# Routing before a mixture of experts: fp32 router on turned rows, and another order of cuts, ranks and gathered halves

## The diff under test

- The router's operand is the fp32 row tile itself, turned by TensorE half by half as the layer norm finishes it, and copied from PSUM to `xT_r` (ScalarE three halves, VectorE the last). The products are plain fp32, with 128 tokens as result rows and 8 experts as columns; nothing is cut or turned back.
- `hi` and `lo` of M+1 stand before the layer norm. `hi` of M+2 and M+3 stand after it, before the exponential of the gates; `lo` of M+2 before `gathered`, that of M+3 behind it.
- The number of runs is worked out right after Pm, and the slot ranks and gate weights behind `gathered` and the `lo` of M+3.
- The first expert product waits for the first gathered half alone, the fifth chunk for the second.

```diff
 # ScalarE
             transposed_hi(6)
             hi()
             root_table(1)
+            hi()
             norm_root(2, 0)
+            for n in range(3):
+                if n == 2:
+                    norm_root(2, 1)
+                act.wait_ge(xr_ps, n + 1)
+                act.activation(xT_r[:, n // 2, 512 * (n % 2):512 * (n % 2) + 512], ps[:, 4 + n, :], ACT.Copy).then_inc(xr_act, 1)
             hi()
-            norm_root(2, 1)
-            transposed_hi(7)
+            hi()
             act.wait_ge(rt_dve, 1)
...
             gathered()
-            hi()
-            hi()
             act.wait_ge(rt_dve, 4)
 # VectorE
             lo()
+            lo()
             layer_norm(2, residual(2))
-            transposed_lo(7)
-            lo()
+            dve.wait_ge(xr_ps, 4)
+            dve.tensor_copy(xT_r[:, 1, 512:1024], ps[:, 7, :]).then_inc(xr_dve, 1)
...
             dve.wait_ge(rt_ps, 1)
-            dve.tensor_copy(heads_first[0:NE, :], ps[0:NE, 4, 0:SEQ]).then_inc(turned_sb, 1)
-            dve.wait_ge(rt_ps, 2)
-            mine(dve.tensor_copy(lg[:, 0, :], ps[:, 4, SEQ:SEQ + TT * NE]))
+            mine(dve.tensor_copy(lg[:, 0, :], ps[:, 0, 0:TT * NE]))
...
                 dve.tensor_scalar(Pm[:, t, :], jrow, rot[:, 0, t:t + 1], None, ALU.is_equal).then_inc(pm_sb, 1)
+            (number of runs, moved up) 
+            lo()
+            gathered()
+            lo()
             (slot ranks, gate weights)
-            (number of runs)
-            gathered()
-            lo()
-            lo()
 # TensorE
             project_out(2, 6, range(2, 4), before=4)
-            turn_x(7, 2 * TT)
-            pe.wait_ge(rout_cut, 2)
-            w = [a.rearrange("p (k e) -> p k e", k=KC) for a in (r_hi, r_lo)]
-            for kc in range(KC):
-                parts_ready(7, kc)
-                ins = mm3(ps[0:NE, 4, 0:SEQ], w[0][:, kc, :], w[1][:, kc, :], xT_hi[:, kc, :], xT_lo[:, kc, :], start=(kc == 0))
+            for t in range(TT):
+                for half in range(2):
+                    pe.wait_ge(x_new, 4 * TT + 2 * t + half + 1)
+                    for c in range(4):
+                        ins = pe.transpose(ps[:, 4 + 2 * t + half, c * P:c * P + P], xn[:, t, 512 * half + c * P:512 * half + c * P + P], ident)
+                    ins.then_inc(xr_ps, 1)
...
+                for kc in range(KC):
+                    if kc % 4 == 0:
+                        if (t, kc) == (1, 4):
+                            pe.wait_ge(xr_dve, 1)
+                        else:
+                            pe.wait_ge(xr_act, 2 * t + kc // 4 + 1)
+                    ins = mm(ps[:, 0, t * NE:t * NE + NE], xT_r[:, t, kc * P:kc * P + P], rout[:, kc, :], start=(t == 0 and kc == 0))
             ins.then_inc(rt_ps, 1)
-            to_tokens(NE, 2, rt_ps)
...
-            def up(bank, n):
+            def up(bank, n, fresh=False):
...
+                    if fresh and u * per % 4 == 0:
+                        pe.wait_ge(xg_l, xg_c.up())
...
-                pe.wait_ge(xg_l, xg_c.up(2))
                 pe.wait_ge(a_dve, a_c.at())
-                up(0, 0)
+                up(0, 0, fresh=True)
```

More of the change, by code:

```diff
@@ L222, in trunk @@
         Pm = area(16384, TT * P).rearrange("p (t j) -> p t j", t=TT)
-        r_hi = t_hi[:, 2304:2304 + KC * NE]
-        r_lo = t_lo[:, 2304:2304 + KC * NE]
+        xT_r = area(14336, TT * D).rearrange("p (t c) -> p t c", t=TT)
         fT_hi = [aT_hi[:, :], t_hi[:, 2560:3072]]
@@ L265, in trunk @@
         wdt_cut = sem("wdt_cut")
-        rout_cut = sem("rout_cut")
+        xr_ps = sem("xr_ps")
+        xr_act = sem("xr_act")
+        xr_dve = sem("xr_dve")
         dt_ps = sem("dt_ps")
@@ L1176, in _ @@
             transposed_lo(3)
-            dve.wait_ge(con_in, 144)
-            small_parts(rout[:, :, :].rearrange("p k e -> p (k e)"), r_hi, r_lo, rout_cut)
             s_c, t_c = Tally(), Tally()
@@ L1260, in _ @@
             dve.tensor_copy(L(7), L(6)).then_inc(rt_dve, 1)
-            dve.wait_ge(rt_ps, 3)
+            dve.wait_ge(rt_ps, 2)
             mine(dve.scalar_tensor_tensor(out=lg[:, 1, :], in0=ps[:, 5, 0:TT * NE], scalar=1000.0, in1=lg[:, 7, :], op0=ALU.add, op1=ALU.mult))
@@ L1268, in _, with gathered, gate, turned @@
                 dve.tensor_scalar(Pm[:, t, :], jrow, rot[:, 0, t:t + 1], None, ALU.is_equal).then_inc(pm_sb, 1)
+            mine(dve.tensor_reduce(l1[:, 0, 0:1], ps[:, 5, 2 * NE:3 * NE], AX_X, ALU.max))
+            settle()
+            mine(dve.tensor_scalar(l1[:, 0, 1:2], l1[:, 0, 0:1], P + 0.5, float(NE), ALU.is_gt, ALU.mult))
+            settle()
+            dve.tensor_scalar(runs[:, 0:1], l1[0:1, 0, 1:2], float(NE), None, ALU.add).then_inc(rt_dve, 1)
+            dve.tensor_scalar(runs[:, 1:2], l1[0:1, 0, 1:2], float(NE - 1), None, ALU.add).then_inc(rt_dve, 1)
+            lo()
+            ga_c, sa_c = Tally(), Tally()
+            def gathered():
+                for b in range(2):
+                    dve.wait_ge(xg_h, ga_c.up())
+                    dve.tensor_tensor(xg_lo[:, 4 * b:4 * b + 4, :].rearrange("p c j -> p (c j)"), ps[:, 1 + 2 * b, :],
+                                      xg_hi[:, 4 * b:4 * b + 4, :].rearrange("p c j -> p (c j)").bitcast(F32), ALU.subtract).then_inc(xg_l, 1)
+            def gate(n, ahead):
+                banks = STEPS[n] // 512
+                dve.wait_ge(s_act, s_c.up())
+                dve.wait_ge(w_used, unit.at(ahead))
+                dve.tensor_tensor(a_w[:, 0:STEPS[n]].rearrange("p (b s) -> p b s", b=banks), a_w[:, 0:STEPS[n]].rearrange("p (b s) -> p b s", b=banks),
+                                  ps[:, 2:2 + banks, :], ALU.mult).then_inc(a_dve, 1)
+            def turned(n):
+                banks = STEPS[n] // 512
+                dve.wait_ge(aT_h, t_c.up())
+                dve.tensor_tensor(gT_lo[n][:, 0:STEPS[n]].rearrange("p (b s) -> p b s", b=banks), ps[:, 6:6 + banks, :],
+                                  gT_hi[n][:, 0:STEPS[n]].rearrange("p (b s) -> p b s", b=banks).bitcast(F32), ALU.subtract).then_inc(aT_l, 1)
+            gathered()
+            lo()
             for k in range(2):
@@ L1291, in _ @@
             mine(dve.tensor_tensor(l1[:, 6, :], l1[:, 7, :], l1[:, 5, :], ALU.mult))
[L1292 to L1298, removed]
-            dve.wait_ge(rt_dve, 4)
-            ga_c, sa_c = Tally(), Tally()
-            def gathered():
-                for b in range(2):
-                    dve.wait_ge(xg_h, ga_c.up())
-                    dve.tensor_tensor(xg_lo[:, 4 * b:4 * b + 4, :].rearrange("p c j -> p (c j)"), ps[:, 1 + 2 * b, :],
-                                      xg_hi[:, 4 * b:4 * b + 4, :].rearrange("p c j -> p (c j)").bitcast(F32), ALU.subtract).then_inc(xg_l, 1)
-            def gate(n, ahead):
-                banks = STEPS[n] // 512
-                dve.wait_ge(s_act, s_c.up())
-                dve.wait_ge(w_used, unit.at(ahead))
-                dve.tensor_tensor(a_w[:, 0:STEPS[n]].rearrange("p (b s) -> p b s", b=banks), a_w[:, 0:STEPS[n]].rearrange("p (b s) -> p b s", b=banks),
-                                  ps[:, 2:2 + banks, :], ALU.mult).then_inc(a_dve, 1)
-            def turned(n):
-                banks = STEPS[n] // 512
-                dve.wait_ge(aT_h, t_c.up())
-                dve.tensor_tensor(gT_lo[n][:, 0:STEPS[n]].rearrange("p (b s) -> p b s", b=banks), ps[:, 6:6 + banks, :],
-                                  gT_hi[n][:, 0:STEPS[n]].rearrange("p (b s) -> p b s", b=banks).bitcast(F32), ALU.subtract).then_inc(aT_l, 1)
-            gathered()
-            lo()
-            lo()
+            dve.wait_ge(rt_dve, 4)
             def weighted(t):
@@ L1794, in _ @@
             project_out(2, 6, range(2, 4), before=4)
-            turn_x(7, 2 * TT)
-            pe.wait_ge(rout_cut, 2)
-            w = [a.rearrange("p (k e) -> p k e", k=KC) for a in (r_hi, r_lo)]
-            for kc in range(KC):
-                parts_ready(7, kc)
-                ins = mm3(ps[0:NE, 4, 0:SEQ], w[0][:, kc, :], w[1][:, kc, :], xT_hi[:, kc, :], xT_lo[:, kc, :], start=(kc == 0))
+            for t in range(TT):
[4 more added lines that the diff above has]
+                    ins.then_inc(xr_ps, 1)
+                if t == 0:
+                    pe.wait_ge(con_in, 144)
+                for kc in range(KC):
[5 more added lines that the diff above has]
+                    ins = mm(ps[:, 0, t * NE:t * NE + NE], xT_r[:, t, kc * P:kc * P + P], rout[:, kc, :], start=(t == 0 and kc == 0))
             ins.then_inc(rt_ps, 1)
-            to_tokens(NE, 2, rt_ps)
             pe.wait_ge(rt_dve, 2)
```

## The computation

```python
x = layer_norm(ALPHA * x + odd_mixer(x, ...))
logits = (x @ w_router).astype(jnp.float32)          # (256, 1024) @ (1024, 8)
top_val, top_idx = lax.top_k(logits, MOE_TOPK)       # 2 of 8 experts
gates = jax.nn.softmax(top_val, axis=-1)
...
g, u = jnp.split(einsum('sd,edf->sef', xr, w_in), 2) # per expert 1024 -> 2 x 3584
act = silu(g) * u * combine
out = einsum('sef,efd->sd', act, w_down)
```

## Where the time went without the edit

| what | value |
|---|---|
| time, median of 3 | 1536.0 us (1535.93 to 1536.82) |
| profiled execution | 1539.5 us, its span 1537.7 us |
| mean granted TensorE clock | 0.984 of full |
| busy: PE, VectorE, ScalarE | 96%, 76%, 63% |
| chain that ended last | PE 90%, VectorE 6%, ScalarE 2% |
| stretch 554 to 574 us (routing) | PE busy 13.72 us, granted clock 0.74, DMA share 0.37 |
| stretch 574 to 590 us (first expert) | PE busy 16.00 us, clock 1.00, DMA share 0.78 |
| stretch 700 to 800 us (experts) | PE busy 100.00 us, clock 1.00, DMA share 1.00 |
| mean of one `hi`, one `lo` of a 128x2048 unit | 1.92 us, 2.29 us |
| router products (128x256 fp32r) | 0.21 us apart until 557.6 us, 0.11 us apart after |

### One profiled run, no edit

How to read it: one execution, slowest core, us unless ns; L and a number is a source line. 1 busy time by engine, 2 the same in 40 slices (tenths; PEclk the granted TensorE clock), 3 DMA queues, 4 the chain that set the end, 5 groups by cost and what they waited for, 6 DMA issues and landing times.

```text
span 1537.7 us, 20755 instructions
## 1 busy us (share of the span) xinstructions
PE 1477.0 (96%) x7803; PEld 1270.1 (83%) x7803; DVE 1173.6 (76%) x903; ACT 972.5 (63%) x791; POOL 36.2 (2%) x39
## 2 busy tenths in 40 slices
PE   6999989999899879999999999999999999999996
PEld 6898779999788768888888888888888888888884
DVE  3589665445644579897898898898888978978997
ACT  4565534434355438777777777778678678767762
POOL 2000100000000010000000000000000000000020
PEclk9999999999999889999999999999999999999998
DMA  9543289545453239999999999999999999999992
GB/s 326 184 140 122 89 305 357 193 164 185 168 168 136 83 110 370 403 372 380 400 377 362 407 370 366 407 374 365 402 379 359 404 383 365 394 393 361 384 401 99
DMA packets 152888, 461.60 MB, mean 300 GB/s; under 512 B 7407, under 2 KB 29999, under 8 KB 152848
## 3 DMA queue, kind: packets, MB, share of 16 engines
q1 hardware_dynamic: 147056, 439.72, 76.3%
q0 software_dynamic: 5792, 21.34, 4.0%
HBM read 444.71 MB, written 16.32 MB: 300 GB/s over the span
## 4 chain that ended last, share of the span: by engine, by line
PE 90%; DVE 6%; ACT 2%; issue 1%; DMA 1%; SPq 0%; DVEq 0%; ACTq 0%
PE ps L1407 87%; PE ps L1852 2%; DVE w_lo L863 1%; DMA raw<-in_even_w_in_dram 1%; DVE stat L940 1%; ACT w_hi L574 1%; DVE xn L948 1%; DVE xn L955 0%; PE ps L1832 0%; DVE t_lo L869 0%; DVE xn L968 0%; PE ps L1497 0%; ACT arena L609 0%; PE ps L1433 0%; ACT arena L630 0%
## 5 line engine op out<-in xcount | busy, mean ns | idle before, releaser
L863 DVE TENSOR_TENSOR w_lo<-raw,w_hi 128x2048 fp32r<-128x2048 f32 x240 | 540.4, 2285 | 82.6 <-ACT w_hi L574 82.5
L574 ACT ACTIVATE w_hi<-raw 128x2048 fp32r<-128x2048 f32 x240 | 451.7, 1915 | 126.3 <-PE ps L1407 116.7
L863 DVE TENSOR_TENSOR spare<-raw,spare 128x2048 fp32r<-128x2048 f32 x168 | 377.8, 2286 | 72.0 <-ACT spare L574 72.0
L1407 PE MATMUL ps<-spare,t_hi 128*128 128x512 f32 x1344 | 415.3, 390 | 0.0
L1407 PE MATMUL ps<-w_hi,t_hi 128*128 128x512 f32 x872 | 345.4, 396 | 7.9 <-DVE t_lo L869 3.5
L574 ACT ACTIVATE spare<-raw 128x2048 fp32r<-128x2048 f32 x168 | 318.1, 1917 | 40.4 <-PE ps L1407 25.5
L1407 PE MATMUL ps<-w_hi,t_lo 128*128 128x512 f32 x872 | 341.9, 392 | 0.0
L1407 PE MATMUL ps<-w_lo,t_hi 128*128 128x512 f32 x872 | 341.4, 392 | 0.0
L1407 PEld LDWEIGHTS ps<-spare,t_hi 128*128 128x128 f32 x1344 | 251.1, 188 | 51.3
L1407 PE MATMUL ps<-spare,t_lo 128*128 128x512 f32 x672 | 261.6, 389 | 0.0
L1407 PE MATMUL ps<-t_hi,w_hi 128*128 128x256 f32 x672 | 194.5, 289 | 6.2 <-DVE w_lo L1078 3.1
(11 more groups left out here) (221 smaller groups left out, 868.6 us busy)
## 6 DMA issues: line engine op xcount, KB each, us to landing
raw<-in_moe_w_in_dram SPq DMA_DIRECT2D x224, 1024.0 KB, 7.6
raw<-in_moe_w_down_dram SPq DMA_DIRECT2D x112, 1024.0 KB, 8.3
raw<-in_ffn_w_in_dram SPq DMA_DIRECT2D x22, 1024.0 KB, 5.3
raw<-in_even_w_in_dram SPq DMA_DIRECT2D x17, 1024.0 KB, 11.1
raw<-in_odd_w_qkv_dram SPq DMA_DIRECT2D x12, 1024.0 KB, 5.0
raw<-in_ffn_w_down_dram SPq DMA_DIRECT2D x11, 1024.0 KB, 5.0
rows_by_slot<-arena POOLq DMA_DIRECT2D x1, 8704.0 KB, 34.0
raw<-in_even_w_out_dram SPq DMA_DIRECT2D x6, 1024.0 KB, 4.9
```

Source lines behind the costliest of these rows:

```text
L574: act.activation(cut_hi[cut_slot(n)], raw[:, n % RAW, :], ACT.Copy).then_inc(hi_done, 1)
L863: dve.tensor_tensor(cut_lo[slot], raw[:, n % RAW, :], cut_hi[slot].bitcast(F32), ALU.subtract).then_inc(lo_done, 1)
L1407: return pe.matmul(o, a, b, start=start, stop=True, skip_group_check=True)
```

## On the chip

The edit hardly moved the run time (+0.33%).

The changed kernel takes 1540.93 us (median of 7, 1539.56 to 1544.62) where the kernel before takes 1536.0 us in the same session (median of 7, 1534.87 to 1539.18). The ratio is 1.0033, 95% interval 1.0022 to 1.0045: slower by some 5.1 us (3.4 to 6.9 us).

What follows compares the result with a forecast made beforehand. The path to the first expert product was taken to set the end, TensorE being gapless afterwards. Terms 8.3 + 2.2 - 3.6 - 1.6 gave plus 5.3 us: 1541.0 us predicted, range 1538.2 to 1543.0.

Steps and rivals of the forecast that it cites:

- The largest term: Before the layer norm: the cut of M+1, now ahead in both queues, delays its start; plus 8.3 us.
- the other three terms: Layer norm to logits minus 3.6 us, clock plus 2.2 us, first product waiting for half the slots minus 1.6 us.
- Layer norm to logits: From layer norm's end to first logits: 5.95 us removed, some 2.4 us remain; minus 3.6 us.
- four turns, one copy and four small products, some 2.4 us: Between layer norm and logits: the work said to remain after the change, where 5.95 us passed before.
- The clock: After TensorE's longer idle stretch: lower clock adds 2 us on the gather, 0.2 us on small products.
- the gather, 6.54 us at the full level: At the gather: expected to begin at the lower clock level for about 4 us; plus 2 us.
- The start on half the gathered slots: First product after the gather: waits for half the slots, need not wait out 1.59 us; minus 1.6 us.
- The claim that the expert loop passes every shift on to the end: Expert loop: TensorE busy without a gap, so moving the first expert product moves the end by as much.
- the claim that the deferred ranks and cuts are off the path: Beside the gather: deferred ranks, gate weights and cuts lie off the path; no time charged.
- The strongest way to the other side: M+1's buffer comes free about 7 us earlier, its cut fills VectorE's idle 2.68 us before the layer norm; 1531 us.
- the two savings: Layer norm to logits, minus 3.6 us, and the first product's start on half the slots, minus 1.6 us.

## Afterwards

### Why the prediction was right, and which of its steps were not

**The main cause of the slowdown is the cut of unit M+1, the second expert weight unit, moved ahead of the layer norm.** Its high part may be written only when TensorE has finished with the unit in that buffer. ScalarE idled 8.26 us for it and VectorE 9.40 us, and the layer norm, in the same queue, started 4.15 us after the buffer came free instead of 4.14 us before. With this one move undone in the changed kernel it took 1533.14 us instead of 1540.93, and its ratio to the kernel before was 0.9975 (0.9962 to 0.9987) instead of 1.0033; with this move alone made in the kernel before the ratio was 1.0065 (1.0043 to 1.0087), about 10 us. The prediction said plus 8.3 us for it, from one row in which ScalarE waited 0.70 us for TensorE, and the traces show 8.29 us.

The total was forecast as plus 5.3 us. From the moment at which that buffer comes free to the first expert product the changed kernel's trace takes 6.00 us more than that of before, and the times differ by 5.1 us (3.4 to 6.9). The largest term and the total hold. That the total came so close is in part luck: the other three terms were mis-sized, one by 2.5 us, and partly cancelled:

- **Layer norm to logits, forecast minus 3.6 us, measured minus 1.13 (5.95 to 4.82 us).** The step that failed is "four turns, one copy and four small products, some 2.4 us". TensorE turned all of the second tile before its first router product, so all eight products of that tile stood behind the turns, not four. Each takes a 128x128 weight tile of its own and stands as two records: the eight made 16 records, 3.58 us with the granted clock at 0.50, some 0.45 us for a product. At the upper level the eight of the first tile took 1.92 us, with the fp32 router put alone into the kernel before. Less four turns (half of 1.78 us) and a copy (0.69 us), the forecast 2.4 us leave some 0.2 us for a product. The 16 weight loads beside the products took 3.49 us, nearly the whole stretch; that they set the pace is read from this and was not tested by itself. The Trainium skill's page "TensorE: Matmul & The Clock Gate", section "LDWEIGHTS (loading the stationary operand)", says that a load takes as long as the tile has columns, divided by 1.2, in nanoseconds; that makes an estimate of 107 ns for 128. At the upper level the 16 loads took 1.86 us, 116 ns each, near that; the 3.49 us at the lower level, 218 ns each, are twice it, and there the measurement decides.
- **The clock, forecast plus 2.2 us: 2 on the gather, 0.2 on the small products.** The step that failed is "the gather, 6.54 us at the full level": the gather before was mostly at the lower level (0.50) already, so there was little to lose. Windows over the kernel before (stretch, length, busy time and count of PE, weight loads, VectorE, ScalarE, GpSimd, then granted clock, DMA share, GB/s) show it: in the last line, the gather, the granted clock is 0.56:

```profile
554.37:560.32 5.95, 5.25 (x31) 3.34 (x30) 5.08 (x6) 3.21 (x5) 0.00 (x0) 0.73 0.01 1
560.32:565.59 5.27, 1.28 (x10) 1.19 (x10) 3.38 (x21) 0.20 (x1) 0.00 (x0) 0.89 0.59 199
565.59:572.13 6.54, 6.54 (x32) 6.35 (x32) 2.74 (x19) 0.60 (x1) 3.48 (x4) 0.56 0.41 163
```

  The same windows over the changed kernel:

```profile
557.00:561.82 4.82, 4.78 (x23) 4.45 (x21) 0.70 (x3) 4.26 (x4) 0.00 (x0) 0.50 0.00 0
561.82:568.11 6.29, 2.31 (x11) 2.21 (x11) 3.38 (x20) 1.42 (x2) 0.00 (x0) 0.50 0.01 1
568.11:574.00 5.89, 5.89 (x31) 5.89 (x32) 3.27 (x6) 0.60 (x1) 0.00 (x0) 0.57 0.35 98
```

  The loss against before fell on the stretch from logits to gather instead: granted clock 0.89 before and 0.50 after, the ten products that count tokens 1.28 us before and 2.30 after, plus 1.02 us. The gather took 6.54 and 6.25 us. TensorE's idle time of 6.80 us ahead of the turns was not needed for that: with the cut in its old place the counts took 2.30 us too. What the moved cut added by the clock in the changed kernel is read against that kernel: 0.46 us at the router and 0.77 us at the gather (5.48 against 6.25 us), 1.2 us in all where 2.2 had been forecast.
- **The start on half the gathered slots, forecast minus 1.6 us, measured minus 2.12 from the gather's start to the first product (8.13 to 6.01 us).** Of this 1.59 is the wait for the second remainder, 0.24 that the product now begins ahead of the recorded end of the gather, and 0.29 a shorter gather. With the wait for both halves restored the product stood 1.59 us behind the gather's end again.

Together, with the layer norm's start 8.29 us later, 8.29 - 0.06 (layer norm) - 1.13 + 1.02 - 2.12 = 6.00 us. The claim that the expert loop passes every shift on to the end held: from the first expert product to the end pass 963.98 us before and 964.28 after. So did the claim that the deferred ranks and cuts are off the path: GpSimd sends the rows from 580.12 us instead of 567.74, and from 574 to 620 us TensorE is busy without a gap. The strongest way to the other side, a buffer free some 7 us earlier, did not occur; for the cut to cost nothing it would have had to be free 8.3 us earlier, as that is how much later the layer norm begins. What it pointed at did exist, though: with the cut left in its old place the rest of the change is a gain, 0.9975 (0.9962 to 0.9987), 3.46 us on the path, less than the 5.2 us forecast for the two savings.

### What to carry to other kernels

Before a preparation is moved ahead of critical work in the same in-order queue, look up which buffer it writes and who reads that buffer last: one row in which the engine already waits for the reader tells the earliest time it can run, and everything behind it in the queue inherits that time. Price narrow fp32 products by measured ones with as large a weight tile (here 0.24 us each at the upper level, 0.45 us at the lower), not by the columns they stream. Where a later stretch is to be charged with a clock loss, read its granted clock before first.

### What the hardware showed that was not expected

Dense records do not mean a rising clock. In the changed kernel TensorE's records fill the time from 550.6 to 561.8 us with turns and with products of 8 columns, but for 0.34 us, and the granted clock over 557.00 to 561.82 was 0.50 with 4.78 of 4.82 us busy. In the kernel before the old router, 128x256 fp32r products, began at 555.70 after the same kind of turns and quickened from 0.21 to 0.11 us apart at 557.6:

```profile
557.15 0.41 PE L1407 MATMUL ps<-t_lo,t_hi 128*8 128x256 f32 x1
557.36 0.41 PE L1407 MATMUL ps<-t_hi,t_lo 128*8 128x256 f32 x1
...
557.73 0.28 PE L1407 MATMUL ps<-t_lo,t_hi 128*8 128x256 f32 x1
557.84 0.28 PE L1407 MATMUL ps<-t_hi,t_lo 128*8 128x256 f32 x1
```

With the cut put back, windows over four stretches (columns as above) show the clock fall from 1.00, reached in the output products, while turns and narrow products went on with two pauses of 0.34 and 1.20 us between them:

```profile
546.00:551.00 5.00, 4.05 (x30) 3.50 (x28) 4.83 (x10) 1.83 (x4) 0.00 (x0) 1.00 0.00 0
551.00:557.00 6.00, 4.92 (x24) 4.33 (x24) 4.47 (x7) 4.70 (x4) 0.00 (x0) 0.64 0.00 0
557.00:562.80 5.80, 2.30 (x10) 2.21 (x10) 2.96 (x18) 0.98 (x2) 0.00 (x0) 0.50 0.55 182
562.80:568.20 5.40, 5.35 (x33) 5.35 (x34) 3.32 (x6) 0.60 (x1) 0.00 (x0) 0.67 0.26 65
```

The stretches mix turns, narrow products and pauses; which of them went with the lower clock was not taken apart here.

The second surprise is how much the clock moves far from the change. The moment at which the buffer of M+1 comes free lies at 546.79 us in the profiled execution of before and at 541.19 us in that of the changed kernel. Windows of the kernel before over 150 to 200, 200 to 250 and 500 to 525 us:

```profile
150.00:200.00 50.00, 47.16 (x242) 39.30 (x242) 34.49 (x56) 24.07 (x36) 6.62 (x5) 0.97 0.42 135
200.00:250.00 50.00, 45.72 (x298) 42.34 (x297) 33.02 (x38) 20.98 (x19) 2.34 (x3) 0.93 0.92 346
500.00:525.00 25.00, 23.07 (x128) 19.78 (x127) 12.52 (x19) 10.82 (x29) 0.00 (x0) 0.93 0.25 85
```

The same windows of the changed kernel:

```profile
150.00:200.00 50.00, 47.16 (x249) 39.52 (x248) 36.03 (x55) 23.60 (x36) 6.64 (x5) 1.00 0.47 150
200.00:250.00 50.00, 45.78 (x318) 42.55 (x317) 31.76 (x33) 21.67 (x21) 2.35 (x3) 0.97 0.92 346
500.00:525.00 25.00, 23.07 (x140) 20.07 (x138) 11.17 (x17) 12.93 (x29) 0.00 (x0) 1.00 0.19 68
```

As an estimate from these rows, 0.03 x 50 + 0.04 x 50 + 0.07 x 25 is 5.3 us, close to the 5.6 us by which that moment stood later before. The estimate is rough, and not all of the lag is in these windows: one and the same remainder on VectorE already began at 32.32 us before and 31.47 us in the changed kernel. The clock does not follow the kernel: the one with both halves waited for, which shares all of that code with the changed one, had 0.97, 0.93 and 0.93 and the same moment at 546.95 us, and the kernel before with the fp32 router alone had 1.00, 0.97 and 1.00 and the moment at 541.26. So one pair of spans can hide an effect of 6 us, and did here.
